# The gating's bias as a product of 104 rows in PSUM, and the tile's last VectorE product in one pass

**Profiler page.** How to read it: one execution, slowest core, us unless ns; L and a number is a source line. 1 busy time by engine, 2 the same in 40 slices (tenths; PEclk the granted TensorE clock), 3 DMA queues, 4 the chain that set the end, 5 groups by cost and what they waited for, 6 DMA issues and landing times.

```text
span 1260.1 us, 17093 instructions; the slowest of 8 cores (1244.5 to 1260.1 us)
## 1 busy us (share of the span) xinstructions
PE 1109.1 (88%) x5372; PEld 486.0 (39%) x5372; DVE 516.1 (41%) x776; ACT 597.9 (47%) x873; POOL 141.1 (11%) x136
## 2 busy tenths in 40 slices
PE   4488987877876688778999999999999999999997
PEld 1133444423222223333444444444444444444443
DVE  4889544455534377773333348540200110020011
ACT  5896755555643455432222247783056126405610
POOL 0389710000000000111110100000000000000000
PEclk9999999889889799988999999999999999999999
DMA  8449656645457367549947535663244125224301
GB/s 230 148 93 210 119 171 128 143 112 131 125 136 207 116 170 172 100 128 192 171 67 100 84 132 198 223 226 109 80 154 151 51 86 188 94 73 161 118 17 51
DMA packets 110626, 169.00 MB, mean 134 GB/s; under 512 B 23142, under 2 KB 72520, under 8 KB 109260
## 3 DMA queue, kind: packets, MB, share of 16 engines
q1 hardware_dynamic: 61948, 132.25, 31.6%
q0 software_dynamic: 48592, 35.66, 20.2%
HBM read 159.49 MB, written 54.53 MB: 170 GB/s over the span
## 4 chain that ended last, share of the span: by engine, by line
PE 69%; DVE 10%; issue 8%; ACT 7%; DMA 5%; DVEq 0%; SPq 0%; ACTq 0%; POOL 0%; POOLq 0%
PE ps L892 18%; PE ps L877 17%; DVE arena L1190 6%; PE ps L639 6%; PE ps L840 4%; PE ps L844 4%; PE ps L855 3%; PE ps L830 2%; PE ps L834 2%; ACT arena L1046 2%; ACT arena L921 2%; DMA arena<-w_in 2%; DVE arena L1187 2%; PE ps L750 1%; DMA arena<-fw 1%
## 5 line engine op out<-in xcount | busy, mean ns | idle before, releaser
L877 PE MATMUL ps<-arena 128*128 128x512 bf16 x1024 | 225.4, 379 | 3.3 <-ACT arena L1140 1.9
L892 PE MATMUL ps<-arena 128*128 128x512 bf16 x1024 | 221.7, 379 | 0.0
L1187 DVE TENSOR_TENSOR arena<-ps,arena 128x1024 bf16<-128x1024 f32 (+1 forms) x128 | 122.4, 957 | 187.7 <-ACT arena L921 104.1
L921 ACT ACTIVATE arena<-ps 128x512 bf16<-128x512 f32 (+2 forms) x208 | 131.0, 631 | 140.9 <-PE ps L840 89.4
L1199 DVE RECIPROCAL stats<-stats 128x1 f32<-128x1 f32 (+1 forms) x50 | 8.1, 161 | 390.6 <-ACT stats L921 390.6
L892 PEld LDWEIGHTS ps<-arena 128*128 128x128 bf16 x1024 | 100.2, 98 | 120.8
L877 PEld LDWEIGHTS ps<-arena 128*128 128x128 bf16 x1024 | 99.4, 98 | 122.2 <-issue 5.1
L924 ACT ACTIVATE tabj<-ps 128x1024 bf16<-128x1024 f32 x32 | 32.8, 1024 | 211.2 <-PE ps L892 198.3
L639 PE MATMUL ps<-arena 128*128 128x512 bf16 x384 | 98.4, 405 | 10.4 <-DVE arena L1190 6.4
L921 ACT ACTIVATE ps<-ps 128x512 f32<-128x512 f32 x128 | 74.7, 584 | 47.2 <-PE ps L877 46.8
L481 POOL TENSOR_TENSOR arena<-arena 128x512 f32<-128x512 f32 x64 | 88.0, 1374 | 56.7 <-ACT arena L921 50.3
(11 more groups left out here) (137 smaller groups left out, 1311.0 us busy)
## 6 DMA issues: line engine op xcount, KB each, us to landing
arena<-wff_bf_scratch SPq DMA_DIRECT2D x64, 512.0 KB, 3.5
arena<-x SPq DMA_DIRECT2D x32, 512.0 KB, 15.9
dk<-arena SPq DMA_DIRECT2D x32, 256.0 KB, 3.0
wff_bf_scratch<-w_ff POOLq DMA_DIRECT2D x16, 512.0 KB, 7.2
arena<-dk SPq DMA_DIRECT2D x32, 256.0 KB, 4.8
dz<-arena SPq DMA_DIRECT2D x32, 256.0 KB, 2.5
arena<-dz SPq DMA_DIRECT2D x32, 256.0 KB, 4.3
bd<-arena SPq DMA_DIRECT2D x32, 256.0 KB, 2.4
```

What stands on the lines that cost most here:

```text
L877: m = pe.matmul(psb(ff1_bank(tb, f)), w1b[n % 3][:, k, (f % 2) * 128:(f % 2) * 128 + 128], hnT[:, k, tb * 512:(tb + 1) * 512], start=(k == ...
L892: m = pe.matmul(psb(2 * s + half), fT[:, f, q * 128:(q + 1) * 128], wff2[:, f, half * 512:(half + 1) * 512], start=(f == 0), stop=(f == 31))
L921: return ac.activation(out=o, in_=in_, func=func, bias=bias, scale=scale)
L1187: return ve.tensor_tensor(out=o, in0=a, in1=b, op=op)
```

**Timings so far.**

| What | Value |
| --- | --- |
| times, three runs | 1260.44, 1420.12, 1420.63 us |
| the profiled execution's own time | 1261.64 us |
| its span (slowest core) | 1260.1 us |
| spans of the eight cores | 1244.5 to 1260.1 us |
| busy of the span: PE, DVE, ACT, POOL | 88%, 41%, 47%, 11% |
| 470 to 552 us, most of the second loop (82 us): PE, DVE, ACT busy | 66.2, 61.5, 37.4 us |

**Reference program.**

```python
def spatial_gating(z, v_gain, w_s, b_s):          # z = gelu(p_a): (8, 2048, 1024)
    u, v = jnp.split(z, 2, axis=-1)
    v = layernorm(v, v_gain)
    vc = v.reshape(bsz, L // CHUNK, CHUNK, A_GROUPS, A_GROUP_DIM)     # 8 groups of 64 columns
    s = jnp.einsum('gts,bcsgd->bctgd', w_s, vc) + b_s.T[None, None, :, :, None]
    return u * s.reshape(bsz, L, A_WIDTH)                             # A_WIDTH = 512

def hyena_mixer(p, ...):      # branch B, runs beside it
    z = x1 * bidir_fft_conv(z, filt[:, 0, 0], filt[:, 0, 1], skip[0])
    z = x2 * bidir_fft_conv(z, filt[:, 1, 0], filt[:, 1, 1], skip[1])

y_a = spatial_gating(...) @ w_out_a;  y_b = hyena_mixer(...) @ w_out_b
m = (g_a * y_a + g_b * y_b) @ w_o     # g_a, g_b: sigmoid gates
h = h + rmsnorm(m)
f = square(relu(rmsnorm(h) @ w_ff1)) @ w_ff2
h = h + rmsnorm(f)
```

**Change tried.** The bias of the gating, which was a per-partition scalar of VectorE's eight products, is now split into three bf16 parts (8 rows each, at partitions 0, 64 and 96 of a 104-row operand whose other rows are zero) and added in bank 7 by one TensorE product with a 0/1 selection matrix of 104 x 512. The eight mixing products accumulate on it. VectorE's last product is one tensor_tensor over 512 columns, and its semaphore counts one per tile in place of eight. Four small loads are added to SyncE's queue in the filter stage, and a memset and nine operations on 8 x 128 elements on VectorE in the second projection.

```diff
+        bsF = view(170 * KB, [104, 128], F32)
+        bsP = view(202 * KB + 512, [104, 128], BF16)
+        bsel = view(203 * KB, [104, 512], BF16)
...
+                    for r in (0, 64, 96):
+                        sp.dma_start(out=bsF[r:r + 8, :], in_=bs_d).then_inc(filt_ld, 16)
+                    sp.dma_start(out=bsel, in_=bsel_d).then_inc(filt_ld, 16)
...
             def gate_mix(i):
                 pe.wait_ge(a_vnb, i + 1)
                 wait_past(pe, a_cp, i)
+                if i == 0:
+                    pe.wait_ge(f_sk, 13)
+                pe.matmul(psb(7), bsP, bsel, start=True, stop=False)
                 for g in range(8):
                     m = pe.matmul(PS[:, 7, g * 64:(g + 1) * 64], wsT[:, g, :], vnb[i % 4][:, g * 64:(g + 1) * 64],
-                                  start=True, stop=True)
+                                  start=False, stop=(g == 7))
                 m.then_inc(a_sp, 1)
 
             def gate_trans(i):
-                pe.wait_ge(a_y, 8 * (i + 1))
+                pe.wait_ge(a_y, i + 1)
...
+            def gate_bias():
+
+                ve.memset(bsP, 0.0).then_inc(f_sk, 1)
+                ve.wait_ge(filt_ld, 96)
+                ve.wait_ge(f_sk, 4)
+                n = 4
+                for part, r in enumerate((0, 64, 96)):
+                    rows = slice(r, r + 8)
+                    for k in range(part + 1):
+                        ve.tensor_copy(out=bsP[rows, :], in_=bsF[rows, :]).then_inc(f_sk, 1)
+                        n += 1
+                        if k < part:
+                            ve.wait_ge(f_sk, n)
+                            tt(bsF[rows, :], bsF[rows, :], bsP[rows, :], ALU.subtract).then_inc(f_sk, 1)
+                            n += 1
+                            ve.wait_ge(f_sk, n)
...
+                    if u == 14:
+                        gate_bias()
...
             def gate_out(i):
                 ve.wait_ge(a_sp, i + 1)
                 wait_past(ve, a_t, i - 2)
-                for g in range(8):
-                    c = slice(g * 64, (g + 1) * 64)
-                    stt(ya[i % 3][:, c], PS[:, 7, c], cpc(C_BST + g), guv[i % 3][:, c], ALU.add, ALU.mult
-                        ).then_inc(a_y, 1)
+                tt(ya[i % 3], psb(7), guv[i % 3][:, 0:512], ALU.mult).then_inc(a_y, 1)
```

More of the change, by code:

```diff
@@ L70, in build_program @@
     wsT_d = dt_in("wsT", [128, 8, 128])
+    bs_d = dt_in("bs", [8, 128])
+    bsel_d = dt_in("bsel", [104, 512], BF16)
     colp_d = dt_in("colp", [128, NCOLP])
@@ L538, in gpsimd_program @@
             load_wg(1)
-            pl.wait_ge(a_y, 8 * NT)
+            pl.wait_ge(a_y, NT)
             pl.wait_ge(a_vnb, NT)
@@ L1067, in gate_in @@
                 ac.wait_ge(a_p, i + 1)
-                wait_past(ac, a_y, 8 * (i - 2))
+                wait_past(ac, a_y, i - 2)
                 act(guv[i % 3], psp(5), AF.Gelu_apprx_tanh).then_inc(a_gv, 1)
@@ L1583, in _constants @@
         _CONST["sel"][[o, 32 + o], o, :] = 1.0
+    bsel = np.zeros((104, 512), np.float32)
+    for r in (0, 64, 96):
+        for g in range(8):
+            bsel[r + g, g * 64:(g + 1) * 64] = 1.0
+    _CONST["bsel"] = bsel.astype(bf)
     t = np.linspace(0.0, 1.0, L, dtype=np.float32)[:, None]
@@ L1617 @@
     colp[:, C_B2] = np.tile(f32(b_filt_b2)[0], 2)
-    colp[:, C_BST:C_BST + 8] = f32(a_b_s)[0].T
     colp[:, C_TNEG:C_TNEG + 16] = c["tneg"]
@@ L1632 @@
         "wsT": np.ascontiguousarray(f32(a_w_s)[0].transpose(2, 0, 1)),
-        "colp": colp, "rowp": rowp, "featsT": c["featsT"],
+        "bs": f32(a_b_s)[0], "bsel": c["bsel"], "colp": colp, "rowp": rowp, "featsT": c["featsT"],
         "fw1": f32(b_filt_w1)[0], "fw2": np.tile(f32(b_filt_w2)[0], (1, 2)), "fw3": f32(b_filt_w3)[0],
```

**Outcome.** New time over old: 0.9907, so faster.

The changed kernel took 1250.28 us (median of 8 runs, 1244.35 to 1394.35). The kernel before, run beside it, took 1259.79 us. The ratio is 0.9907, 95% interval 0.9882 to 0.9931: of some 1258 us, 11.7 us less (8.7 to 14.8). The forecast was 6.5 us less.

A forecast was written before the change was run, and what follows sets the result against it. Neither TensorE nor VectorE is full in the gating stretch; TensorE's waits for VectorE's last product count. From 1261 us, 10 gained, 3 given back for the bias product and 0.5 for preparation: 1254.5 us, between 1247 and 1262.

The forecast's parts named there:

- What bounds the stretch: Gating tiles in the second convolution: only TensorE's waits for VectorE's last product count, at most 0.93 us in 14, 13 us.
- what is lost again: Gating stretch: loads of the first result's rows and ScalarE's evictions end other waits next, so 10 of 13 us kept.
- The term of the bias product: TensorE in the gating tiles: 0.3 to 0.4 us a tile, 5 to 6 us in all, about half on the path, 3 us.
- The preparation: VectorE's memset and nine tiny operations, where it mostly waits for ScalarE: 2 to 3 us of work, 0.5 us counted.
- The 276 ns of a pass of before: VectorE's last product of a gating tile: eight passes over 64 columns at 276 ns each, overlapped about 1.6 us.
- the right sum of the two: VectorE's last product, eight passes to one: VectorE loses 0.93 us a tile, 15 us in all.
- my first expectation for the eight passes: Eight plain passes put back, bias product kept: gating stretch returns to 206 to 210 us, time to 1258 to 1264 us.

**Why the prediction was right in direction and short by about half.**

**Main cause.** The gain is the earlier release of four transposes a tile. TensorE works its queue in order, and the transposes of a gating tile stand in it in the middle of the second convolution loop, waiting for VectorE's last product. That product shrank from eight passes (1.62 us a tile) to one (0.69 us), and TensorE's wait for it from 18.4 us in 14 tiles to 5.2 us in 7. The stretch in which the gating tiles run became 12.5 us shorter (206.8 to 194.3 us, mean of the cores), which agrees with the measured 0.93% of the kernel (11.7 us, 8.7 to 14.8; 1259.79 to 1250.28 us by the medians). Two added operations that hold VectorE for 0.86 us a tile cost 13.6 us of the stretch when they stood ahead of the product and 2.7 us when they stood behind it. VectorE's load was the same in both; only the release moved. With VectorE's eight passes put back and the bias product kept, the whole gain was gone (ratio to the kernel before 1.0012, 0.9989 to 1.0035), so moving the bias to TensorE gains nothing by itself.

**What bounds the stretch.** The prediction said that neither TensorE nor VectorE was full and that only what TensorE waits for counts: at most 0.93 us in 14 waits, 13 us. That held: the wait fell by 13.2 us on the slowest cores, and by 12.7 us in the mean of all. With the bias product left out the kernel was 13.0 us faster than before (ratio 0.9897; 9.9 to 16.0 us). The 690 ns for one pass over 512 columns with an operand in PSUM were measured as taken from the merge (692 ns). By the Trainium skill, "VectorE: DVE Perf Modes", section "The TRN2 errata — SBUF-src ops pay a fixed extra latency per instruction", an fp32 tensor_tensor add of N columns takes (N + 151)/0.96 ns. For 512 columns it gives 691 ns, and the trace agrees for this product, with one operand in PSUM and a bf16 result (690 ns). For 64 it gives 224 ns, an estimate by that page, and a plain product over 64 columns measured 215 ns.

**The step that failed: what is lost again.** The prediction kept 10 of the 13 us, as loads and ScalarE's evictions would end other waits next, and so discounted 3 us. That loss did not come: the kernel without the bias product gained the 13 us whole. On the slowest cores the wait for the loads of the first result's rows went from 8.9 to 7.6 us, VectorE's eviction stayed at 5.8 us, ScalarE's eviction in step one went from 5.0 to 4.8 us; one wait of the first result's products for VectorE grew, from 0.9 to 1.8 us. All waits of TensorE in the stretch other than that for the last product came to 33.9 us before and 32.6 us after, means of the eight cores, and to 34.6 us with the bias product left out. So they stood beside the wait for the product and not behind it, and shortening that one lengthened them by 0.7 us where the prediction had 3. As far as these times show, this term is over half of the gap of 5.2 us between the forecast of 6.5 us and the measured 11.7 us. The rest lies in the bias product, put at 3 us on the path, and in the preparation, put at 0.5 us.

**The term of the bias product.** It was put at 0.3 to 0.4 us a tile after a product of 34 rows in the same loop. It measured 0.22 us, 3.5 us for 16 tiles, as a full product does. The timeline of TensorE in the changed kernel (start us, us, line) shows both kinds; line 768 is the bias product and line 710 the product of 34 rows:

```profile
493.85 0.38 PE L709 MATMUL ps<-arena 128*128 128x512 bf16 x1
494.16 0.39 PE L710 MATMUL ps<-arena 34*128 34x512 bf16 x1
494.48 0.39 PE L711 MATMUL ps<-arena 128*128 128x512 bf16 x1
494.70 0.38 PE L714 MATMUL ps<-arena 128*128 128x512 bf16 x1
494.92 0.38 PE L768 MATMUL ps<-arena 104*128 104x512 bf16 x1
495.14 0.40 PE L770 MATMUL ps<-arena 128*128 128x64 bf16 x8
495.37 0.38 PE L726 MATMUL ps<-arena 128*128 128x512 bf16 x1
495.59 0.38 PE L727 MATMUL ps<-arena 128*128 128x512 bf16 x1
496.17 0.38 PE L709 MATMUL ps<-arena 128*128 128x512 bf16 x1 [0.20 <-ACT arena L1057]
```

Starts are what counts, since matmuls overlap. From the line before the 34-row product to it 0.31 us pass, from it to the next 0.32 us. The 104-row product starts 0.22 us after its predecessor, and the next one 0.22 us after it. By the Trainium skill, "TensorE: Matmul & The Clock Gate", section "LDWEIGHTS (loading the stationary operand)", a weight load's time hangs on its columns and not on its rows. The trace agrees within 5 ns for the load itself (98 ns for 104 rows, 98 ns for 128, 93 ns for 34); it is not the load's length that made the 34-row product's gaps. What made them was not settled.

How much of the 3.5 us was on the path is only in part settled. In the second convolution loop almost nothing was: two products later in the same slot TensorE waits for ScalarE's eviction, 0.42 us in the kernel before and 0.20 us in the changed one (last row above), seven times. From the first to the last start of its 34-row product the loop took 95.7 us with the bias product and 95.6 us without it (102.7 us in the kernel before). For the stages around the loop the record is divided. The whole stretch was 194.3 us with the product and 194.8 us without, in one execution each. The kernel's time was 1.3 us shorter without it by the ratios (0.9897 against 0.9907, intervals overlapping), and the mean of the cores' spans 3.0 us shorter, across two series of runs. So the 3 us of the prediction may be too many, but are not refuted. Further products were hidden less: with four in place of one, 48 more steps of 0.22 us, 10.4 us, the stretch was 8.6 us longer and the mean span 6.6 us.

**The preparation.** It was counted as 0.5 us on the path of 2 to 3 us of work. It was 2.4 us of VectorE plus 0.8 us of gaps, and the stretch behind it began at 357.2 us instead of 357.1 in the mean of the cores: nothing that shows.

**What a pass costs.** The 276 ns of a pass of before were read as the price of 64 columns. They are not: the same eight passes as plain products, without a per-partition scalar, took 215 ns each. With them the kernel kept about half of the gain (ratio 0.9956, 0.9929 to 0.9984). With the column scalar back, even one of zeros, they took 277 ns and the gain was gone (ratio 1.0012, 0.9989 to 1.0035). So the gain has two parts, the scalar that left with the bias and the seven passes saved. In VectorE's time they are of similar size (26.0 to 18.3 to 11.0 us for 16 tiles); in the second convolution loop they were worth 3.7 us and 2.9 us, and in the mean of the cores' spans 8.6 us and 3.1 us, so that the share of each in the kernel's time is known only roughly. The prediction had the right sum of the two and did not need the split; my first expectation for the eight passes did, and missed by it.

**What to carry to other kernels.**

In a stretch where two engines hand work to each other, price the last operation before a handover by the wait that it ends, and the same time behind the handover by much less: 0.86 us a tile, 13.8 us in all, cost 13.6 us ahead of the release and 2.7 us behind it. When such a wait is shortened, look whether the other waits of the queue stand behind it or beside it before taking a discount; here they stood beside it, and the full 13 us came. Work moved onto the other engine is free only as far as that engine has a wait in the same slot: in the loop one product of 0.22 us a tile cost 0.1 us in all, and three more a tile cost 2.8 us of their 5.3 us.

**What the runs showed of the hardware that was not expected.**

- A per-partition scalar column costs VectorE about 60 ns an instruction in these shapes: 276 ns against 215 ns over 64 columns from PSUM. In the kernel before, from 560 to 860 us, the same form with such a column took 1284 ns over 1024 columns from SBUF, and a plain product over 1024 columns 1225 ns. With an immediate as the scalar, 512 columns from PSUM took 689 ns, as much as a plain product (690 ns).
- A product of 104 rows steps like one of 128 rows (0.22 us), while one of 34 rows has 0.1 us more on either side (0.31 and 0.32 us).
